# A two-layer hybrid trunk: the recurrence gates' block-diagonal multiplications done as four 64x64 quarters of the array

**Profile.** How to read it: one execution, slowest core, us unless ns; L and a number is a source line. 1 busy time by engine, 2 the same in 40 slices (tenths; PEclk the granted TensorE clock), 3 DMA queues, 4 the chain that set the end, 5 groups by cost and what they waited for, 6 DMA issues and landing times.

```text
span 826.1 us, 10325 instructions
## 1 busy us (share of the span) xinstructions
PE 810.0 (98%) x4221; PEld 683.6 (83%) x4221; DVE 537.9 (65%) x549; ACT 419.7 (51%) x543; POOL 67.0 (8%) x131
## 2 busy tenths in 40 slices
PE   7999999999999999999999999999999999999997
PEld 5898898888878888888779989988888788888885
DVE  5798998556666464645478869975468545645652
ACT  5556878634444343443445588865336434443431
POOL 7331000000220000000111200000003000000000
PEclk9999999999999999999999999999999999999999
DMA  9875555444458466653448745444554466555511
GB/s 283 256 255 165 166 165 170 137 169 153 133 174 287 171 209 202 201 171 135 155 125 276 272 130 190 154 154 153 168 188 153 158 225 208 199 179 188 194 52 51
DMA packets 80017, 148.07 MB, mean 179 GB/s; under 512 B 7138, under 2 KB 27746, under 8 KB 79971
## 3 DMA queue, kind: packets, MB, share of 16 engines
q1 hardware_dynamic: 79552, 147.40, 54.0%
q10 hardware_dynamic: 418, 0.02, 0.0%
HBM read 146.36 MB, written 1.05 MB: 178 GB/s over the span
## 4 chain that ended last, share of the span: by engine, by line
PE 95%; DVE 2%; issue 1%; DMA 1%; ACT 1%; POOL 0%; SPq 0%; DVEq 0%; POOLq 0%; ACTq 0%
PE work L636 17%; PE work L638 17%; PE work L637 17%; PE acc L636 9%; PE acc L638 8%; PE acc L637 8%; PE work L628 4%; PE work L630 4%; PE work L629 4%; PE work L768 1%; PE acc L699 1%; PE work L722 1%; DMA weights_raw<-in_w_in 1%; PE acc L712 1%; PE work L732 1%
## 5 line engine op out<-in xcount | busy, mean ns | idle before, releaser
L1300 DVE TENSOR_TENSOR weights_lo<-weights_raw,weights_hi 128x2048 fp32r<-128x2048 f32 x132 | 301.7, 2290 | 164.5 <-ACT weights_hi L945 164.4
L945 ACT ACTIVATE weights_hi<-weights_raw 128x2048 fp32r<-128x2048 f32 x132 | 252.6, 1915 | 220.0 <-PE work L638 127.6
L636 PE MATMUL work<-weights_hi,act_a_hi 128*128 128x512 f32 x544 | 214.6, 395 | 1.9 <-DVE lru_uc L1650 1.9
L638 PE MATMUL work<-weights_hi,act_a_lo 128*128 128x512 f32 x544 | 212.1, 390 | 0.0
L637 PE MATMUL work<-weights_lo,act_a_hi 128*128 128x512 f32 x544 | 211.9, 389 | 0.0
L636 PEld LDWEIGHTS work<-weights_hi,act_a_hi 128*128 128x128 f32 x544 | 102.2, 188 | 23.6 <-issue 2.6
L638 PEld LDWEIGHTS work<-weights_hi,act_a_lo 128*128 128x128 f32 x544 | 102.1, 188 | 21.4
L637 PEld LDWEIGHTS work<-weights_lo,act_a_hi 128*128 128x128 f32 x544 | 102.2, 188 | 20.4
L636 PE MATMUL acc<-weights_hi,act_b_hi 128*128 128x512 f32 x240 | 94.3, 393 | 0.0
L638 PE MATMUL acc<-weights_hi,act_b_lo 128*128 128x512 f32 x240 | 93.5, 390 | 0.0
L637 PE MATMUL acc<-weights_lo,act_b_hi 128*128 128x512 f32 x240 | 93.4, 389 | 0.0
(11 more groups left out here) (182 smaller groups left out, 893.6 us busy)
## 6 DMA issues: line engine op xcount, KB each, us to landing
weights_raw<-in_w_in SPq DMA_DIRECT2D x43, 1024.0 KB, 5.3
weights_raw<-in_w_ffn_down SPq DMA_DIRECT2D x22, 1024.0 KB, 4.9
weights_raw<-in_w_ffn_gate SPq DMA_DIRECT2D x20, 1024.0 KB, 5.1
weights_raw<-in_w_ffn_up SPq DMA_DIRECT2D x20, 1024.0 KB, 5.1
weights_raw<-in_w_pa SPq DMA_DIRECT2D x8, 1024.0 KB, 5.0
weights_raw<-in_w_pb SPq DMA_DIRECT2D x8, 1024.0 KB, 5.0
weights_raw<-in_w_o SPq DMA_DIRECT2D x8, 1024.0 KB, 4.8
weights_raw<-in_w_ffn_gate SPq DMA_DIRECT2D x4, 512.0 KB, 4.1
```

Of the source, the lines that this page charges most:

```text
L636: mm(dst, xh, wh, start=first, stop=False)
L638: return mm(dst, xl, wh, start=False, stop=final)
L945: activate(w_hi[:, SLOT[n], :], raw[:, n % RAW, :], ACT.Copy).then_inc(hi_done.sem, 1)
L1300: v.tensor_tensor(w_lo[:, SLOT[n], :], raw[:, n % RAW, :], bits(w_hi[:, SLOT[n], :]), ALU.subtract).then_inc(split_done.sem, 1)
```

**Starting point.**

- median of 3 runs: 828.32 us (828.12 to 828.65)
- profiled execution: 828.05 us, span 826.1 us
- TensorE multiplications: 810.0 us busy, 98% of the span
- TensorE weight loads: 683.6 us, 83%
- VectorE: 537.9 us, 65%
- ScalarE: 419.7 us, 51%
- GpSimd: 67.0 us, 8%
- chain that ended last: TensorE 95%, VectorE 2%, issue 1%, DMA 1%, ScalarE 1%
- granted TensorE clock: 0.999 of full speed (2.4 GHz)

**Computes.**

```python
def rglru_branch(u, gate, conv_w, conv_b, w_a, b_a, w_x, b_x, lam):
    ...                                     # uc: width-4 causal convolution of u
    ub = uc.reshape(B, S, LRU_BLOCKS, LRU_BLOCK_DIM)      # 16 blocks of 64
    r = jax.nn.sigmoid(jnp.einsum("bsnd,nde->bsne", ub, w_a) + b_a).reshape(B, S, LRU_WIDTH)
    i = jax.nn.sigmoid(jnp.einsum("bsnd,nde->bsne", ub, w_x) + b_x).reshape(B, S, LRU_WIDTH)
    log_a = -LRU_C * r.astype(jnp.float32) * jax.nn.softplus(-lam.astype(jnp.float32))
    a = jnp.exp(log_a)
    mult = jnp.sqrt(-jnp.expm1(2.0 * log_a))
    b = mult * i.astype(jnp.float32) * uc.astype(jnp.float32)
    _, h = lax.associative_scan(_lin_rec_combine, (a, b), axis=1)
    return (h * jax.nn.gelu(gate.astype(jnp.float32))).astype(u.dtype)
```

**Change tried.** Each chunk's gates are now four multiplications, each of a 64x64 matrix with 64 rows of the chunk: rows 0 to 63 or 64 to 127 of the array by gate a's or gate x's columns. Gate a's results stay in their half of the partitions; gate x's cross to the other half, so that the four take four different quarters of the array. Two chunks are done together: gate a of both fills one bank, gate x of both the next. ScalarE evacuates gate a as before, and gate x with one sigmoid for each half of the partitions, reading one half and writing the other. The bias of gate x is loaded with its halves exchanged, by two transfers in place of one. The weights are kept side by side in half of the space, and the clearing of the unused quarters is gone.

```diff
-        bd_a, bd_x = (QT[:, k:k + 4, :].rearrange("p a (b d) -> p (a b) d", b=2) for k in (0, 4))
+        gate_w = QT[:, 0:4, :].rearrange("p a (b d) -> p (a b) d", b=2)
...
-        gates_mm = signal("gates_multiplied", 8)
+        gates_mm = signal("gates_multiplied", 4)
...
-                                      lru_bx.rearrange("l (k b) e -> (l k) (b e)", b=2),
+                                      None,
                                       lru_lambda.rearrange("l (k p) -> (l k) p", p=P))):
                 row = (0 if i == 0 else CW + i - 1) * DEPTH * KD
+                if part is None:
+
+                    for b in range(2):
+                        sp.dma_start(vec_rows[row:row + DEPTH * KD, 64 - 64 * b:128 - 64 * b],
+                                     lru_bx.rearrange("l (k b) e -> b (l k) e", b=2)[b]).then_inc(rows_loaded, 16)
+                    continue
                 sp.dma_start(vec_rows[row:row + part.shape[0], :], part).then_inc(rows_loaded, 16)
...
-                        sp.wait_ge(*cleared.at(l, 2))
+                        if not first:
+                            sp.wait_ge(*x_done.at(l - 1, 4))
                         for b in range(2):
-                            for dst, src in ((bd_a, lru_wa), (bd_x, lru_wx)):
-                                sp.dma_start(dst[64 * b:64 * b + 64, :, 64 * b:64 * b + 64],
+                            for i, src in enumerate((lru_wa, lru_wx)):
+                                sp.dma_start(gate_w[64 * b:64 * b + 64, :, 64 * i:64 * i + 64],
                                              src[l].rearrange("(k b) d e -> b d k e", b=2)[b]
-                                             ).then_inc(bd_loaded.sem, 16)
+                                             ).then_inc(gate_w_loaded.sem, 16)
...
-            nc.gpsimd.memset(bd_a, 0.0).then_inc(cleared.sem, 1)
-            nc.gpsimd.memset(bd_x, 0.0).then_inc(cleared.sem, 1)
...
-                    for c in range(c0, c1):
-                        dst = claim(l, "gates", c)
-                        pe.wait_ge(*uc_done.at(l, c + 1))
-                        mm(dst[:, 0:S], bd_a[:, c, :], UC[:, c, :], start=True, stop=True)
-                        mm(dst[:, S:2 * S], bd_x[:, c, :], UC[:, c, :], start=True, stop=True
-                           ).then_inc(gates_mm.sem, 1)
+                    for pair in range(c0, c1, 2):
+                        dsts = [claim(l, "gates", c) for c in (pair, pair + 1)]
+                        pe.wait_ge(*uc_done.at(l, pair + 2))
+                        for c in (pair, pair + 1):
+                            cols = slice(S * (c - pair), S * (c - pair) + S)
+                            for i in range(2):
+                                for b in range(2):
+                                    rows = slice(64 * b, 64 * b + 64)
+                                    to = 64 * b if i == 0 else 64 - 64 * b
+                                    last = mm(dsts[i][to:to + 64, cols], gate_w[rows, c, 64 * i:64 * i + 64],
+                                              UC[rows, c, :], start=True, stop=True)
+                        last.then_inc(gates_mm.sem, 1)
...
-                    for c in range(c0, c1):
-                        act.wait_ge(*gates_mm.at(l, c + 1))
-                        ps = bank("gates", c)
-                        activate(h_lru[:, c, :], ps[:, 0:S], ACT.Sigmoid, bias=vec[:, 5, c:c + 1])
-                        done(activate(IG[:, c, :], ps[:, S:2 * S], ACT.Sigmoid, bias=vec[:, 6, c:c + 1]),
-                             gates_done, c + 1)
+                    for pair in range(c0, c1, 2):
+                        act.wait_ge(*gates_mm.at(l, pair // 2 + 1))
+                        for c in (pair, pair + 1):
+                            cols = slice(S * (c - pair), S * (c - pair) + S)
+                            ins = activate(h_lru[:, c, :], bank("gates", pair)[:, cols], ACT.Sigmoid,
+                                           bias=vec[:, 5, c:c + 1])
+                        done(ins, gates_done, pair + 1)
+
+                        for c in (pair, pair + 1):
+                            cols = slice(S * (c - pair), S * (c - pair) + S)
+                            for b in range(2):
+                                rows, at = slice(64 * b, 64 * b + 64), slice(64 - 64 * b, 128 - 64 * b)
+                                ins = activate(IG[rows, c, :], bank("gates", pair + 1)[at, cols], ACT.Sigmoid,
+                                               bias=vec[at, 6, c:c + 1])
+                        done(ins, gates_done, pair + 2)
```

More of the change, by code:

```diff
@@ L244, in trunk @@
         panel_used = signal("panel_used", NPAN)
-        bd_loaded = signal("blockdiag_loaded", 64)
+        gate_w_loaded = signal("gate_weights_loaded", 64)
         pre_loaded = signal("gain_pre_loaded", 32, -16)
@@ L306, in trunk @@
             sem(n) for n in ("rows_loaded", "pos_loaded", "sinks_loaded", "history_done"))
-        cleared = signal("blockdiag_cleared", 2)
         vec_ready = signal("layer_vectors_ready", 1)
@@ L563, in layer @@
                         rstd_of(n, ms_done.at(l, m + 1), l * 10 + step)
[L564 to L568, removed]
             for_layers(pool, layer)
@@ L795, in first_products @@
                         t_panel_product("kv", j, acc[:, 2, :], xn_hi, xn_lo, 1).then_inc(panel_used.sem, 1)
-                    pe.wait_ge(rows_loaded, 16 * 5)
+                    pe.wait_ge(rows_loaded, 16 * 6)
                     nc.tensor.transpose(acc[:, 1, 0:P], vec_rows[:, :], ident[:, :]).then_inc(vec_turned, 1)
@@ L815, in layer @@
                 f_product("u", 1, xn_hi, xn_lo)
-                pe.wait_ge(*bd_loaded.at(l, 64))
+                pe.wait_ge(*gate_w_loaded.at(l, 64))
                 for j in range(2, 4):
```

**Estimate beforehand.** TensorE was taken to bound the kernel, busy 98% of the span. Eight gate blocks, each 0.48 us shorter (1.73 to 1.25 us), save 3.8 us in all, giving 824.5 us, between 822.0 and 830.7 us; faster 0.63.

**Outcome.** Run time stayed within half a per cent, down by 0.46%.

The changed kernel takes 824.47 us (median of 4 runs, 824.11 to 824.79) against 828.36 us for the kernel before beside it (828.12 to 828.65): a ratio of 0.9954, 95% interval 0.9941 to 0.9966, so 3.9 us faster.

The account below looks back on a forecast made before the run.

Parts of the forecast that it names:

- The bottleneck: Gate multiplications in the two layers: TensorE, busy 98% of the span, has no idle time ahead of them; saves 3.8 us.
- Four quarters at once: Gate blocks: all four quarter multiplications of a chunk run at once, where attention products show two at once.
- The block's size: Each of eight gate blocks: 2 x 0.43 + 0.29 us, plus 0.1 us for issue, 1.25 us in place of 1.73 us.
- The way to the other side: Gate blocks: quarters sharing rows don't overlap, a block takes 2.0 us, the kernel 2.2 us later, 830.5 us; slower 0.27.
- ScalarE: Gate evacuations: two more a pair, 0.36 to 0.46 us each; idle time of 3.82 and 1.93 us takes up 0.7 to 0.9.
- The rest: GpSimd's cleared blocks and the extra small load lie off the path; no size given.

**Why the prediction was right, and where a step of it was not.**

- **The bottleneck.** The prediction held that TensorE bounds the kernel where the gates are multiplied, so that what a block of four gate multiplications saves there is saved at the end. Right: a block went from 1.73 to 1.22 us, eight of them make 4.0 to 4.1 us, and the kernel went from 828.4 to 824.5 us. From the first block to the end of the profiled executions the difference is 4.0 us (772.0 and 768.0 us), so the blocks account for all of it.
- **Four quarters at once.** It expected the four 64x64 quarters of a chunk to run together, by analogy with the attention products, whose column halves had run two at a time. Right, and this is the main cause of the outcome: in the first block four records of multiplications are in flight where the kernel before has one. With gate x kept in its own half of the partitions, so that only two quarters are different, a block took 2.06 us and the kernel 831.2 us, 6.7 us more than the changed one and 0.34% slower than the kernel before. With whole-array multiplications put back under the new banks, waits and evacuations it took 828.0 us against 828.1 us for the kernel before, so none of the gain is theirs.
- **The block's size.** It put a block at 0.86 us of multiplying, 0.29 us at the edges, taken from the attention products, and 0.1 us of allowance: 1.25 us. Measured 1.22 us, or 0.86 us and 0.36 us at the edges. The edges were 0.07 us a block dearer than the attention products had shown, and the allowance, which came from no measurement, covered that: that the predicted 824.5 us meets the measured 824.47 us so closely is in part luck.
- **The way to the other side.** It named quarters that share rows as the risk: they might not overlap, which would leave two at a time, a block of 2.0 us and 830.5 us. The price was about right (two at a time measured 2.06 us and 831.2 us), the condition was not met: in the changed kernel quarters that share rows are among the four in flight, and with two that share rows issued one directly after the other the kernel still took 824.5 us and the block 1.21 us.
- **ScalarE.** It held that the two additional evacuations a pair cost 0.36 to 0.46 us each, 0.7 to 0.9 us, and vanish in idle time. They vanish: with the new evacuations and whole-array multiplications the kernel took the time of the kernel before. But the size was wrong. This is the step that missed: the evacuation of a pair grew from 1.55 to 2.77 us, by 1.2 us, since the half-height ones follow each other at 0.48 us (four in 1.92 us, one lasting 0.47 us) where full ones follow at 0.36 us. The 0.36 us was read from full-height instructions. Nothing showed in the time, because ScalarE still had 0.23 us to spare at the tightest place; with gate a evacuated by halves as well that was gone, TensorE waited 0.9 us for ScalarE in all, and the kernel took 825.3 us, 0.8 us more. The intervals of the two overlap, but the profiles differ by 1.3 us from the first block to the end (769.3 and 768.0 us).
- **The rest.** It held that GpSimd's clears and the additional small load lie off the path. From the first block on that fits: the shorter blocks make up the whole difference, and nothing is left for the clears. Neither the clears nor the load was tried by itself, and a small effect ahead of the first block would be lost in the spread of its start (53.5 to 54.9 us from profile to profile).

**What to carry to other kernels.**

A block-diagonal product of 64x64 blocks on the whole array spends half of it on zeros; here it paid to split it only when the pieces landed in four different quarters, and sending one gate's results to the other half of the partitions is what brought that about. Splitting without crossing lost 0.34%: count the distinct quarters, not the multiplications. Price an evacuation by halves from instructions of that height, and look at how much idle time the evacuating engine keeps at its tightest place.

**What the runs showed of the hardware that was not expected.**

- An activation (ScalarE's instruction) of 64 partitions by 256 columns takes as long as one of 128 partitions (0.47 us), and four in a row take 1.92 us, 0.48 us apart, where full-height ones are 0.36 us apart. The crossing is not the reason: the four took 1.91 us where nothing crossed, and 1.90 us for gate a by halves. (The whole pair took 2.64 us without crossing against 2.77 us with it.) Each of the four works on the other half than the one ahead of it, and no run tells this apart from the half height: why they follow each other more slowly stays open.
- The Trainium skill, TensorE: Matmul & The Clock Gate, Part 3, "The mechanism", says in one sentence that weight loads overlap multiplications in flight "only when row_grp differs" (the group of array rows that an instruction uses). The trace differs from that sentence: from 55.17 to 55.18 us four weight loads for the next pass are in flight beside four multiplications, which between them hold all rows, and in the kernel before, from 54.24 to 54.25 us, one load of the whole array beside one multiplication of the whole array. The measurement decides. The same section also names a background weight buffer as a way to load early, and that would fit; no run shows the buffer itself. With the quarters that share rows issued one after the other the block was no longer (1.21 us).
- A block of quarters between whole-array products costs some 0.36 us at its edges (1.22 us less twice 0.43 us), and about the same, 0.34 us, where only two quarters run at once (2.06 us less four times 0.43 us). With whole-array multiplications in the same place there is none (1.72 us is four times 0.43 us), so it comes with the quarters; what the array does in that time is not shown. Over eight blocks it is 8 x 0.36 = 2.9 us: the gain of 3.9 us is what is left of an ideal 8 x 0.87 = 7.0 us.
